# Moving the first tile's output projection into the last head pair of a two-layer encoder

## The diff under test

The plan of the mixer gets the units `RS` (row sums), `OP` (a third of one output projection of 128 tokens by 512 channels) and `H2` (transposition of 128 tokens) in the last head pair. All 32 pooling units (`PB`, `PW`) go to the fifth pair, where 12 of them were. The products of w_out move from steps `PAIR_AT[5]+3` and on to `PAIR_AT[4]+20` and on. The loads of x tile 0, mix tile 0 and x tile 1 are issued earlier; mix tile 0 is loaded without its last block, which VectorE writes straight into the tile. A second FFN-in weight tile is loaded before the stage's end. In layer 0 the first `stg<-w_ada` products of the mixer start at step 6 in place of 1, with their loads issued in the stage before. Buffers are placed anew for this. The tiles 1 to 7 are treated as before.

```diff
@@ mixer_plan
-    rest = [s for s in range(PAIR_AT[4] + 8, PAIR_AT[5]) if s not in at]
-    rest = [rest[i] for i in spread(min(12, len(rest)), 0, len(rest))]
-    rest += spread(32 - len(rest), PAIR_AT[5], PAIR_AT[6] - 2)
-    for s, u in zip(rest, pool):
-        put(s, u)
+    free = [s for s in range(PAIR_AT[4] + 4, PAIR_AT[5]) for _ in range(2 - len(at.get(s, [])))]
+    for i, u in zip(spread(32, 0, len(free)), pool):
+        put(free[i], u)
+    b5 = PAIR_AT[5]
+    put(b5 + 8, ("RS",))
+    for i, s in enumerate(spread(24, b5 + 9, b5 + 26)):
+        put(s, ("OP", i // 3, i % 3))
+    for s in range(4):
+        put(b5 + 29 + s, ("H2", s))
...
-    where = spread(8 * len(pieces), 1, PAIR_AT[2] + 30)
+    where = spread(8 * len(pieces), 6, PAIR_AT[2] + 30)
...
-    for k, s in enumerate(spread(8, PAIR_AT[5] + 3, PAIR_AT[6] - 4)):
+    for k, s in enumerate(spread(8, PAIR_AT[4] + 20, PAIR_AT[5] + 6)):
         bg.setdefault(s, []).append(("wo", k))
@@ sync_engine
+                    if n - 4 - NX == 24:
+                        bg_loads(18)
...
-                if s == PAIR_AT[5] + 3:
+                if s == PAIR_AT[5] - 6:
+                    e.wait_ge(s_un, UT[(l, "QK", 5, 1, 3)]["n"] + 1)
+                    load_x3(0)
+                if s == PAIR_AT[5] + 2:
                     e.wait_ge(s_un, UT[(l, "QK", 5, 1, 7)]["n"] + 1)
-                    load_x3(0)
-                    load_x3(1)
-                if s == PAIR_AT[5] + 24:
-                    e.wait_ge(s_mo[0], 16 * (12 * l + 11))
-                    e.wait_ge(s_mo[1], 16 * (12 * l + 10))
+                    e.wait_ge(s_mo[0], 16 * (12 * l + 9))
+                    e.wait_ge(s_mo[1], 16 * (12 * l + 8))
                     for i in range(2):
                         e.wait_ge(s_po[i], 16 * (4 * l + 1))
-                    load_mix(0)
-                if s == PAIR_AT[5] + 30:
+                    e.dma_start(out=mxs[0][:, 0:7, :], in_=mix_scr[0:7, :, 0:512].rearrange("k p n -> p k n")).then_inc(s_mx[0], 16)
+                    load_x3(1)
+                if s == PAIR_AT[5] + 20:
                     load_wi(0)
+                    e.wait_ge(s_pv, l * NCH + PAIR_AT[5])
+                    load_wi(1)
...
-            for n in range(1, 3):
-                load_wi(n)
+            load_wi(2)
@@ tensor_engine, unit
+                elif u[0] == "OP":
+                    q, pq = u[1:]
+                    s, nh = divmod(q, 2)
+                    if q == 0 and pq == 0:
+                        e.wait_ge(s_bgD, WO_CNT[l])
+                        e.wait_ge(s_mx[0], 16 * (4 * l + 1))
+                    if q == 0 and pq == 2:
+                        e.wait_ge(s_nm, first_block(l))
+                    ks = ((0, 1, 2), (3, 4), (5, 6, 7))[pq]
+                    for k in ks:
+                        mm = e.matmul(bank, lhsT=mxs[0][:, k, s * 128:(s + 1) * 128], rhs=wout_sb[:, k, nh * 512:(nh + 1) * 512],
+                                      start=(k == ks[0]), stop=(k == ks[-1]), skip_group_check=True)
...
-            row_sums(0, 0)
-            row_sums(0, 1)
-            for q in range(8):
-                proj(0, q)
-            for s in range(4):
-                turn("h2", 0, s)
@@ scalar_engine, in the steps of the mixer (and no longer at the head of the FFN stage)
+                if s in (PAIR_AT[5] + 6, PAIR_AT[5] + 7):
+                    mix_squares(0, s - PAIR_AT[5] - 6)
+                if s in SQ0_AT:
+                    x_squares(0, SQ0_AT[s])
+                if s == ROOT0_AT:
+                    x_root(0)
@@ vector_engine, take (and no longer at the head of the FFN stage)
+                elif u[0] == "OP":
...
+                    if q == 0 and pq == 0:
+                        e.wait_ge(s_rm, 8 * l + 1)
+                        e.wait_ge(s_x3[0], 16 * x3_count(l, 0))
+                    if pq > 0:
+                        e.wait_ge(s_xo, 192 * l + 3 * q + pq)
+                    if pq == 1:
+                        e.tensor_tensor(out=xs, in0=bank, in1=xs, op=ALU.add).then_inc(s_xo, 1)
+                    else:
+                        e.scalar_tensor_tensor(out=xs, in0=bank, scalar=rsm[:, 2 * pq + s:2 * pq + s + 1], in1=xs, op0=ALU.mult, op1=ALU.add).then_inc(s_xo, 1)
...
+                        dst = mxs[0][:, 7, :] if ev == ("C", 2, 0, 0) else M[:, x * 512:(x + 1) * 512]
+                        op = e.tensor_tensor(out=dst, in0=pb[4], in1=L[:, :], op=ALU.mult)
...
+                if s in H2_AT:
+                    for r in H2_AT[s]:
+                        h2_row(0, r)
+            mod3(0)
             stage_end()
```

More of the change, by code:

```diff
@@ L245, in add @@
             nonlocal n, ua, ud
-            act = key[1] == "PW" or (key[1] == "QK" and (key[3] == 0 or key[2] == 0))
-            ua, ud = ua + act, ud + (not act and key[1] != "AD")
+            act = key[1] in ("PW", "RS", "H2") or (key[1] == "QK" and (key[3] == 0 or key[2] == 0))
+            own = key[1] in ("AD", "RS", "OP", "H2")
+            ua, ud = ua + (act and not own), ud + (not act and not own)
             table[key] = dict(n=n, bank=bank, act=act, cnt=ua if act else ud, prev=last.get(bank))
@@ L323, in build_nc @@
     for i in range(2):
+        v16_1_at = place[0]
         V16.append(sb("V16_%d" % i, [128, 32, 192], BF16))
@@ L370, in build_nc @@
     place[0] = after_wt
+    wqk0_at = place[0]
     for i in range(2):
@@ L373, in build_nc @@
     assert place[0] <= nc.sbuf_top
+    place[0] = wqk0_at
+    junk5 = sb("junk5", [128, D_], BF16)
     xts = []
@@ L385, in build_nc @@
     assert place[0] <= base + 8 * S_ * 2
+    hT3 = sb("hT3", [128, 8, 512], BF16)
+    osq = [sb("osq%d" % i, [128, 3, 512], BF16) for i in range(2)]
+    h2 = [sb("h2_%d" % i, [128, D_], BF16) for i in range(3)]
+    wis.append(sb("wis1", [128, 8, 2, 256], BF16))
+    assert place[0] <= v16_1_at
     xt3s.append(sb("xt3_2", [128, 4, D_], F32))
     mxs.append(sb("mx1", [128, 8, 512], BF16))
-    wis += [sb("wis%d" % i, [128, 8, 2, 256], BF16) for i in (1, 2)]
-    h2 = [sb("h2_%d" % i, [128, D_], BF16) for i in range(3)]
-    hT3 = sb("hT3", [128, 8, 512], BF16)
+    wis.append(sb("wis2", [128, 8, 2, 256], BF16))
     hTn = sb("hTn", [128, 8, 512], BF16)
@@ L394, in build_nc @@
     sil = [sb("sil%d" % i, [128, 512], F32) for i in range(2)]
-    osq = [sb("osq%d" % i, [128, 3, 512], BF16) for i in range(2)]
     junk3 = sb("junk3", [128, D_], BF16)
@@ L519, in build_nc, with first_block @@
         ROW_NO[k] = i
-    def proj_bank(tt, q):
-        return 0 if tt == 0 and q % 2 == 1 else 4
+    def first_block(l):
+        return l * NEV + EV_NO[PAIR_AT[5] + 3] + 1
+    OP_LAST = {}
+    for s, us in PLANS[0][0].items():
+        for u in us:
+            if u[0] == "OP":
+                OP_LAST[u[1] // 2] = max(s, OP_LAST.get(u[1] // 2, 0))
+    SQ0_AT = {OP_LAST[s] + 2: s for s in range(4)}
+    assert len(SQ0_AT) == 4
+    ROOT0_AT = OP_LAST[3] + 3
+    H2_AT = {ROOT0_AT: (0, 1), ROOT0_AT + 1: (2,), ROOT0_AT + 2: (3,)}
     def place_free(e, l, prev):
@@ L530, in place_free @@
             e.wait_ge(s_mc, MOD_NO[prev[2:]])
+        elif prev[1] == "RS":
+            e.wait_ge(s_rm1, 8 * l + 1)
+        elif prev[1] == "OP":
+            e.wait_ge(s_xo, 192 * l + 3 * prev[2] + prev[3] + 1)
+        elif prev[1] == "H2":
+            e.wait_ge(s_hT3, ROW_NO[(l, "h2", 0, prev[2])] + 1)
         else:
@@ L874, in unit @@
                                           rhs=bandw[:, gi, var, c0:c0 + t1 - t0], start=(m == 4 * tt), stop=True, skip_group_check=True)
+                elif u[0] == "RS":
+                    e.wait_ge(s_osq, 16 * l + 2)
+                    for mi in range(2):
+                        for s in range(4):
+                            for c in range(3):
+                                mm = e.matmul(bank[:, (mi * 4 + s) * 2:(mi * 4 + s) * 2 + 2], lhsT=osq[mi][:, c, s * 128:(s + 1) * 128], rhs=onesb[:, 0:2],
+                                              start=(c == 0), stop=(c == 2), skip_group_check=True)
+                elif u[0] == "OP":
[10 more added lines that the diff above has]
+                                      start=(k == ks[0]), stop=(k == ks[-1]), skip_group_check=True)
+                elif u[0] == "H2":
+                    n = ROW_NO[(l, "h2", 0, u[1])]
+                    e.wait_ge(s_h2, n + 1)
+                    for c in range(8):
+                        mm = e.transpose(out=bank.bitcast(BF16)[:, c * 128:(c + 1) * 128], in_=h2[n % 3][:, c * 128:(c + 1) * 128], identity=identb[:, :])
                 else:
@@ L1026, in tensor_engine @@
                     unit(u)
+            e.drain().then_inc(s_oss, 2)
+            e.drain().then_inc(s_op, 8)
+            e.drain().then_inc(s_tr3, 4)
             stage_end()
@@ L1046, in proj @@
                 G = t * 8 + q
-                b = proj_bank(tt, q)
+                b = 4
                 if q == 0:
-                    e.wait_ge(s_bgD, WO_CNT[l])
```

(93 more changed lines are left out.)

## The program it belongs to

```python
for l in range(DEPTH):
    mod = c_act @ w_ada[l] + b_ada[l]
    sh1, sc1, g1, sh2, sc2, g2 = jnp.split(mod, 6, axis=-1)
    h = rmsnorm(x, norm_mix[l]) * (1.0 + sc1[:, None]) + sh1[:, None]
    z = h @ w_in[l]
    qa, ka, va, ub, qc, kc, vc = jnp.split(z, splits, axis=-1)
    oa = rmsnorm(from_heads(dilated_mixture_attention(...)), norm_a_out[l])
    ob = multiscale_pool(ub, w_pool[l], pool_scale[l])
    oc = rmsnorm(from_heads(neighbourhood_attention(...)), norm_c_out[l])
    mix = jnp.concatenate([oa, ob, oc], axis=-1) @ w_out[l]
    x = x + g1[:, None] * mix
    h2 = rmsnorm(x, norm_ffn[l]) * (1.0 + sc2[:, None]) + sh2[:, None]
    gate, up = jnp.split(h2 @ w_ffn_in[l], 2, axis=-1)
    x = x + g2[:, None] * ((jax.nn.silu(gate) * up) @ w_ffn_out[l])
return rmsnorm(x, norm_final)
```

## Baseline

| | layer 0 | layer 1 |
|---|---|---|
| profiled execution, its own time (both layers) | 3562.95 us | |
| span of its slowest core, core 0 | 3561.1 us | |
| PE, DVE, ACT busy, share of the span | 90%, 44%, 38% | |
| wait of the chain for `stg<-w_out` in the last pair | 22.85 us | 22.40 us |
| last `mixo` to the first matmul of L1097 | 742.47 to 787.50 us | 2455.39 to 2501.28 us |
| the last store of `mixo` in the chain | 3.22 us | 3.58 us |
| updates of x in the projection, each (L1653, L1655, L1657) | 0.75, 0.70, 0.54 to 0.76 us | the same |
| PE busy in the FFN's first 88 us (788 to 876) | 87.37 us | |

### One profiled run, no edit

How to read it: one execution, slowest core, us unless ns; L and a number is a source line. 1 busy time by engine, 2 the same in 40 slices (tenths; PEclk the granted TensorE clock), 3 DMA queues, 4 the chain that set the end, 5 groups by cost and what they waited for, 6 DMA issues and landing times.

```text
span 3561.1 us, 57327 instructions; the slowest of 8 cores (3511.4 to 3561.1 us)
## 1 busy us (share of the span) xinstructions
PE 3193.1 (90%) x20995; PEld 1589.9 (45%) x21362; DVE 1563.6 (44%) x2384; ACT 1357.6 (38%) x1954; POOL 75.8 (2%) x106
## 2 busy tenths in 40 slices
PE   3878988769999999999999998875999999999998
PEld 2434553334444444444444555442444444444444
DVE  4545654556335334344233555555533333333332
ACT  3645556642322222322211566774232232232221
POOL 1000001000000000000000000000000000000000
PEclk9988998879999999999999999997999999999999
DMA  8599849646559468576544543736533323323321
GB/s 215 189 174 157 179 106 165 139 118 239 167 162 233 145 167 192 147 187 187 145 122 115 118 104 83 152 84 177 196 142 142 131 106 142 132 105 142 112 101 72
DMA packets 349390, 524.60 MB, mean 147 GB/s; under 512 B 189248, under 2 KB 271296, under 8 KB 324800
## 3 DMA queue, kind: packets, MB, share of 16 engines
q1 hardware_dynamic: 254288, 437.45, 41.4%
q0 software_dynamic: 78704, 37.32, 9.7%
q10 hardware_dynamic: 16128, 46.14, 3.5%
HBM read 475.31 MB, written 105.92 MB: 163 GB/s over the span
## 4 chain that ended last, share of the span: by engine, by line
PE 75%; DMA 6%; ACT 6%; issue 5%; DVE 5%; SPq 3%; ACTq 0%; DVEq 0%
PE psall L1097 31%; PE psall L1111 17%; PE psall L844 7%; PE psall L1061 5%; PE psall L850 5%; DMA stg<-w_ada 2%; PE psall L997 2%; ACT SX L1260 1%; PE psall L1016 1%; DMA stg<-w_out 1%; DMA wis<-wi_scr 1%; PE psall L1073 1%; PE psall L932 1%; PE psall L1006 1%; SPq L664 1%
## 5 line engine op out<-in xcount | busy, mean ns | idle before, releaser
L1097 PE MATMUL psall<-hT,wis 128*128 128x512 bf16 x5518 | 1246.7, 381 | 31.6 <-DMA wis<-wi_scr 10.8
L1097 PEld LDWEIGHTS psall<-hT,wis 128*128 128x128 bf16 x5632 | 549.5, 98 | 688.9 <-issue 41.6
L1111 PE MATMUL psall<-wosb,actb 128*128 128x512 bf16 x2749 | 621.3, 382 | 29.8 <-DVE actb L1703 20.1
L1352 ACT ACTIVATE sil<-psall 128x512 f32<-128x512 f32 x352 | 210.0, 597 | 1006.9 <-PE psall L1097 1005.3
L1260 ACT ACTIVATE SX<-psall 128x1024 bf16<-128x1024 f32 (+2 forms) x456 | 431.1, 960 | 393.6 <-PE psall L932 111.5
L1703 DVE TENSOR_TENSOR actb<-psall,sil 128x512 bf16<-128x512 f32 x352 | 243.4, 691 | 748.5 <-ACT sil L1352 748.5
L1111 PEld LDWEIGHTS psall<-wosb,actb 128*128 128x128 bf16 x2816 | 273.4, 98 | 351.6 <-issue 39.6
L844 PE MATMUL psall<-hT,wqk 128*128 128x512 bf16 x1453 | 356.4, 387 | 40.2 <-issue 7.6
L1710 DVE TENSOR_TENSOR xt<-psall,xt 128x512 f32<-128x512 f32 x128 | 88.4, 691 | 402.0 <-PE psall L1111 402.0
L1061 PE MATMUL psall<-wout_sb,mx 128*128 128x512 bf16 x994 | 241.5, 384 | 7.0 <-DVE xt L1657 5.0
L850 PE MATMUL psall<-wT,hT 128*128 128x512 bf16 x971 | 232.5, 383 | 10.6 <-DVE vst L1508 2.1
(11 more groups left out here) (116 smaller groups left out, 2510.8 us busy)
## 6 DMA issues: line engine op xcount, KB each, us to landing
wis<-wi_scr SPq DMA_DIRECT2D x176, 1024.0 KB, 6.0
stg<-w_ada SPq DMA_DIRECT2D x48, 512.0 KB, 8.6
vu_scr<-vst SPq DMA_DIRECT2D x128, 192.0 KB, 2.1
stgf<-w_ada SPq DMA_DIRECT2D x48, 512.0 KB, 11.3
wi_scr<-w_ffn_in POOLq DMA_DIRECT2D x32, 704.0 KB
xt<-w_ffn_out SPq DMA_DIRECT2D x44, 512.0 KB, 6.3
V<-vu_scr SPq DMA_DIRECT2D x108, 192.0 KB, 7.0
xt<-x SPq DMA_DIRECT2D x32, 512.0 KB, 5.7
```

The lines of the kernel that those rows point to most:

```text
L1097: mm = e.matmul(pb[(j % 2) * 2 + gi], lhsT=wis[nl % 3][:, k, gi, (j % 2) * 128:(j % 2) * 128 + 128], rhs=hT3[:, k, :], start=(k == 0), sto ...
L1111: mm = e.matmul(pb[4 + g % 2], lhsT=actb[:, j, s * 128:(s + 1) * 128], rhs=wosb[:, j, nh * 512:(nh + 1) * 512], start=(j == 0), stop=(j == ...
L1352: e.activation(out=sil[J % 2][:, :], in_=pb[(j % 2) * 2], func=AF.Silu).then_inc(s_sil, 1)
```

## On the chip

Run time went up by 2.9%.

The kernel became slower: the ratio of the new time to the old is 1.0287, with a 95% interval of 1.0247 to 1.0326.

A forecast was written before the change was run, and what follows sets the result against it. TensorE was taken to wait for others around the change. Per layer -40 - 15 + 10 + 8 + 10 = -27 us, both layers -54, w_ada loads -9: -63 us, giving 3,500 us, range 3,468 to 3,535.

The forecast's parts named there:

- The stage's end, -40 us: From the pair's last normalisation to the first FFN matmul: nearly all of 45 us leaves the path, 40 us gained per layer.
- The fifth pair, "about 10 us longer": Fifth pair and neighbourhood: twenty more pooling units and most w_out products make it about 10 us longer per layer.
- -15 for the w_out wait: Last head pair: earlier w_out loads save 15 of the 22.9 us wait behind two x loads, per layer.
- +8 for the units: Sixth pair: loses pooling units, gets 24 VectorE updates and ScalarE squares and copies, about 8 us longer per layer.
- The start of the FFN, +10 us: FFN start: 4 MB of loads take 15 to 20 us, TensorE has work for 7; about 10 us lost per layer.
- The first w_ada loads, -9 us: Layer 0: earlier w_ada loads remove most of a 10.8 us wait, 9 us gained.
- The rival named for a slower kernel: ScalarE waits inside the pair for the mix tile, 25 us per layer, and units cost 36, not 18: 3,586 us.
- net term of -7 us for the sixth pair: Sixth pair, per layer: 15 us credited for the w_out wait against about 8 us for the added units.

## Review

### Why the prediction was wrong

The forecast was 3,500 us, 63 us faster, from six terms. The kernel took 3663 to 3666 us. The main cause: in the fifth and sixth head pair up to two units stand in a step, and their two PSUM banks were emptied only behind the next step's exponential and mask product, which need that step's scores, so TensorE, ScalarE and VectorE ran one after the other in a circle of waits. With that emptying moved ahead of the exponential, and nothing else changed, the same kernel took 3508.1 us. The reordering is worth 156.6 us in it, against 23 us (3561.5 to 3538.3) in the kernel before.

Point by point, with medians of the eight cores per layer:

- **The stage's end, -40 us.** Right: from the last exponential to the first FFN matmul 50.5 us became 9.1 and 9.3, which is -41.
- **The fifth pair, "about 10 us longer".** This step failed. It added up busy times: 77.6 us of TensorE in a window of 99 left room, and so the price of twenty units seemed to be their own time. The pair went from 68.7 to 123.8 us (layer 1). With only the pooling units moved, in an otherwise old kernel, it took 123.7 us: this part of the change alone costs 87 to 90 us (3648.1 and 3651.2 against 3561.5 us). The units' own time was too low as well: with the banks emptied first in both kernels the pair went from 66.4 to 91.1 us in layer 0 and from 61.5 to 80.0 in layer 1, so 18.5 to 24.7 us stand where 10 were forecast, and the rest of the 55 us is the circle, the lower clock included. The question not asked was when each of the two banks comes free. With one unit to a step, a unit needs the bank of the step before last, whose emptying has a whole step of slack; behind a step with two, it needs one of the last step, and the emptying stands behind an exponential that needs scores of the present step.
- **The clock.** The forecast had no term for it. TensorE's granted clock was 0.98 in the fifth pair of layer 1 before and 0.76 in the changed kernel, where it stood idle 39.7 us of 128.2; that is a mix of 2.4 and 1.2 GHz. Eight matmuls of 512 columns took 1.89 us at a granted clock of 1.00 and 3.52 us at 0.50. The Trainium skill says in "TensorE: Matmul & The Clock Gate", What's actually happening, that an idle TensorE falls to 1.2 GHz and returns to 2.4 GHz after activity; the trace agrees, as 0.76 came back to 0.96 when the waits went. So the waits came first, and the clock made them dearer. Between the changed kernel and the one that empties first, the window of the same work shrank by 49.3 us (128.2 to 78.9): 20.5 us of it in TensorE's busy time (88.49 to 68.02), 28.8 us in its idle time. The kernels differ in one order of instructions, so both parts hang on it; what the waits would cost at a held clock was not tried.
- **The sixth pair, -15 for the w_out wait and +8 for the units.** Both terms failed. The wait is gone from the chain, but it had no 15 us to give: the 22.9 us in the chain were the time of a transfer, during which the engines worked. VectorE stood idle for w_out 8.9 and 10.2 us on core 0, and 3.0 and 5.8 us in the median of the cores, which is about the most that its end could save. The units cost far more than 8 us. The pair took 88.7 us instead of 54.7 (layer 1), so with the wait taken off they cost 34 to 40 us. With the banks emptied first it took 64.4 us, against 53.8 in the kernel before with that same order, where VectorE idled 1.2 us for w_out: 10.6 us, near the forecast. So here the units' own time was forecast about right, and the miss was the circle. The 24 updates of x are the emptying here: each stands behind a mask product, and within each group of three one waits for the one before.
- **The start of the FFN, +10 us.** Right in size and in the main mechanism: tile 0 took 147.1 us in layer 1 instead of 137.2 (149.3 instead of 137.6 in layer 0). In layer 0 the slowest core's chain holds 11.9 us of the second mix tile's load, for which TensorE stood idle 8.2 us; the same chain holds 8.4 us of a load of w_ffn_out rows further on.
- **The first w_ada loads, -9 us.** Right in direction, too small, and for a like reason as with w_out: 10.8 us was the transfer's piece of the chain, while TensorE stood idle for 17.4 to 22.2 us, by core. The first pair of layer 0 fell from 131.0 to 107.8 us, and the fourth began 16.0 us earlier. No run has this edit alone.

The rival named for a slower kernel had the right kind, engines that stop each other in order, but the wrong trigger (a load on ScalarE) and too small a price, 18 us per layer more for the units; it was 3,586 us. No DMA wait stood in either pair of layer 1 on core 0. In the kernel that empties first, the differences to the kernel before are -16.7 at the start, +15.9 and +11.3 in the fifth pairs, +8.2 and +9.7 in the sixth, -42.7 and -42.0 at the stage's end, +10.3 and +10.1 in FFN tile 0: -55.9 us, and measured were 3508.1 - 3561.5 = -53.4. The forecast's -63 us is close to that sum by luck. 23 us of it are the reordering's own, which the forecast did not have: between two kernels that both empty first, the change is worth about 30 us. And its net term of -7 us for the sixth pair was 15 to 17 us too low, while the gain at the start was put 8 us too small.

The rule of order is also on a page: the Trainium skill says in "PSUM — Partial Sum Buffer", Engine vs sequencer instructions, that the queues of ScalarE and VectorE are strictly first in, first out. The trace agrees: at 2401.80 us DVE did the mask product and at 2402.34 us emptied a bank that TensorE had filled before, though the emptying was ready earlier. The Trainium skill also says in "Perfetto Trace Analysis", Optimization Strategy, that a gap that repeats can mean too little SBUF or PSUM for the next tile. Here two banks were enough: with them emptied earlier, ScalarE's wait for scores in the fifth pair of layer 1 fell from 72.9 to 8.0 us.

### What to carry to other kernels

Before work is put into the free time of a loop over in-order engines, write down for one step the whole circle of each buffer: who fills it, behind which instruction it is emptied, and whether that instruction needs something of the step that waits. Room in busy time is no room if this circle closes; here it turned a forecast of -63 us into +101. What is ready first (the banks of the last step's units) belongs ahead of what isn't (the exponential of this step), and the denser the steps, the more this order is worth: 0.7% with one unit in a step, 4.3% with up to two.

A transfer's piece in a chain of waits is not its price. Read the idle time of the engine that waits: 22.9 us in the chain were 8.9 us of VectorE's idle time in one place, and 10.8 us in the chain were 22.2 us of TensorE's in another.

### What the runs showed of the hardware that was not expected

The granted clock answered to short waits. In the fifth pair of layer 1 TensorE was idle 39.7 us in many pieces, none of its waits for a bank longer than 2.6 us, and the clock was 0.76; with the same work and 10.9 us idle (78.90 - 68.02) it was 0.96. In the sixth pair of layer 1, to its last exponential, it was 0.71 in the changed kernel and 0.71 with the pooling units one to a step, and 0.82 where the banks were emptied first.
